# A scan step in another order: fewer places for the projection products, and the first join product at the head of the step

## The chip, the cores and the metric

The kernel runs on the 8 cores of one Trainium2 chip. Each core computes its own 256 of the 2048 tokens and, since a scan needs all tokens ahead of (or behind) its own, also redoes the state part of the scan for the other seven blocks of tokens. No core waits for another. The metric is the device time in microseconds of the slowest core.

## The reference, cut to what matters

```
h = rmsnorm(x); proj = h @ w_in          # 1024 -> 6176: pool input, gates, q, k, v, logits
q, k, v = silu(conv5(q|k|v)); q, k l2-normalised; g, beta from the logits
per head and chunk of the sequence, forward and backward:
  L = strict_lower((beta*k) k^T * decay);  T = inverse(I + L)
  u = T (beta*v);  w = T (beta*k*exp(gc));  a = (q k^T) * decay
  v_new = u - w S;  o = (q*exp(gc)) S + a v_new;  S = S*exp(g_last) + k'^T v_new
y = [pool branch | rmsnorm(o_fwd + o_bwd)] * silu(gates);  out = rmsnorm(x + y @ w_out)
```

## The kernel before, in words

There are four blocks of code, one after the other, with a barrier between them: `stage_first` (norms, the first projections), `stage_beside` (scan steps -1 to 11, projections of k, q and v beside them), `stage_own` (scan steps 12 to 17 with the core's own output, projections of the pool input and gates beside them) and `stage_output`. Each engine has one instruction list, written by hand and executed in order; semaphores tie the lists together.

A scan step handles one chunk of 128 tokens for 8 heads, as two lanes (d = 0, 1) of 4 heads each. In step n three chunks are in work: j = n-1 gets its state update, n gets its inverse joined, e = n+1 gets its triangular matrix made and its small inverses computed. For chunk e the route is this, and it runs over five queues:

1. PE: the gram product k k^T (L1077) into bank A[d].
2. DVE: `lt` = gram * w * decay (L1322), 8 instructions. It also waits for ScalarE's exp of the decay (L1233).
3. SP: store of `lt` to l_rows in HBM (L876), a wait until it has landed (L881), load of its 16x16 diagonal blocks (L884).
4. POOL: `invert_blocks`, forward substitution over the blocks, a chain of small instructions from L1376 to L1388. After a third and after two thirds of it POOL may do splits of projection weights (w_lo, L227) in between.
5. SP: wait for the inverse, stores of the inverted blocks (L918, L920), a wait until they have landed, loads of `tm` (L925) and `x_odd` (L929), the inverse as full rows.
6. PE, in step n = e: the three joins, in which blocks of 16, 32 and 64 rows are combined. Each is a left product (L1007, the last one L991), a mask or copy on DVE (L1295, L1287), a turn (L1019, L1026), a right product (L1052, L1043) and an addition on DVE (L1306). The first left product, `join_left(n, 0)`, waits for `tm` and `x_odd`.

Between the parts of a step stand places, `fill(q)`. `spread()` deals the projection products (L248, 24 to a unit) over them by SHARE. ScalarE, DVE, POOL and SP do at the same place what belongs to a unit that ended there: ScalarE evacuates it and splits the next weights (w_hi, L221), POOL makes w_lo, SP loads further weights (L235) after a wait for a w_lo. Convolutions on DVE (L268) and the finish of a unit on ScalarE come at the next place of CALM.

PE's order in a step: scan_ks (L945), fill 0, gram of e (L1077), fill 1, scan_y (L955), fill 2, join_left 0 (L1007), fill 3, scan_o (L966, L968) and the query gram (L1093) in own steps, join_right 0 (L1052), fill 4, scan_s (L980), fill 5, join_left 1, and so on. DVE's order: scan_r (L1245), `lt` of e, packing of lt of n for the first join (L1278), fills 0 to 2, mask of join 0 (L1295), fill 3 and so on. SP's order: load of v, fill 0, store of lt and load of its blocks, fill 1, load of k, fills 2 and 3, load of the decay rows, fills 4 to 9, then route part 5, then fills 10 to 12. POOL's order: fills 0 to 3, the inversion with fills 4 and 5, 6 and 7 inside, fill 8, the decay mask (L1412) and q scale (L1419), fills 9 to 12.

Of the kernel before, what the change touches and what calls it, by code (L numbers as in the profile page):

```python
# [21 lines left out]
ALU = mybir.AluOpType  # L22
# [151 lines left out]
SHARE = (8, 5, 5, 10, 5, 8, 8, 14, 8, 8, 16, 10, 22)  # L174
# [3 lines left out]
CALM = (0, 4, 6, 8, 11, 12)  # L178
# [685 lines left out]
def step_loads(sp, sh, sc, n, fill):  # L864
# [44 lines left out]
    for q in range(4, 10):  # L909
        fill(q)  # L910
# [20 lines left out]
    for q in range(10, POSITIONS):  # L931
        fill(q)
# [50 lines left out]

def join_left(pe, sh, sc, n, l):

    e, s = n + 1, LEVELS[l]
    if not packed(l):
        for d in range(2):
            pe.wait_ge(sc.joined, lane(n * NL + l, d))
            for u in range(HG):  # L990
# [39 lines left out]
def join_right(pe, sh, sc, n, l):  # L1030

    e = n + 1
    for d in range(2):
        pe.wait_ge(sc.m_out, lane(n * NL + l + 1, d))
        if l:
            pe.wait_ge(sc.turned, lane(n * (NL - 1) + l, d))
        elif is_own(e):
            pe.wait_ge(sc.at_done, lane(own_index(e) + 1, d))
# [25 lines left out]
def step_tensor(pe, sh, sc, n, fill):  # L1064

    j, e = n - 1, n + 1
    if is_step(j):
        scan_ks(pe, sh, sc, j)
    fill(0)
    if is_step(e):  # L1070
        for d in range(2):
            pe.wait_ge(sc.k_in[e % NK][d], (e // NK + 1) * 16)
            if n >= 1:
                pe.wait_ge(sc.m_out, lane(n * NL, d))
            k = sc.k[e % NK][d]
            for u in range(HG):
                last = pe.matmul(quads(sc.A[d])[:, u, :], k[:, u, :], k[:, u, :], start=True, stop=True)  # L1077
            last.then_inc(sc.kk_ps, 1)
    fill(1)
    if is_step(j):  # L1080
        scan_y(pe, sh, sc, j)
    fill(2)
    if is_step(n):
        join_left(pe, sh, sc, n, 0)
    fill(3)
    if is_step(j):
        scan_o(pe, sh, sc, j)
    if is_own(e):
        for d in range(2):
            pe.wait_ge(sc.q_in[d], (own_index(e) + 1) * 16)  # L1090
            pe.wait_ge(sc.joined, lane(n * NL, d))
            for u in range(HG):
                last = pe.matmul(quads(sc.B[d])[:, u, :], sc.k[e % NK][d][:, u, :], sc.q[d][:, u, :], start=True, stop=True)  # L1093
            last.then_inc(sc.kq_ps, 1)
# [5 lines left out]
    fill(5)  # L1100
    if is_step(n):
        join_left(pe, sh, sc, n, 1)
    fill(6)
    if is_step(n):
        join_turn(pe, sh, sc, n, 1)
    fill(7)
    if is_step(n):
        join_right(pe, sh, sc, n, 1)
    fill(8)
# [5 lines left out]
    fill(9)  # L1115
# [3 lines left out]
    fill(10)  # L1119
    if is_step(n):  # L1120
        join_right(pe, sh, sc, n, 2)
    fill(11)
    if is_step(n):
# [8 lines left out]
    fill(12)  # L1132
# [40 lines left out]
def step_scalar(act, sh, sc, n, fill):  # L1173
# [6 lines left out]
    fill(2)  # L1180
    fill(3)
    if is_step(j):
        scan_out(act, sh, sc, j)
    fill(4)
# [8 lines left out]
    fill(5)  # L1193
    fill(6)
    if is_step(n):
        turned_out(act, sh, sc, n, 1)
    fill(7)
    fill(8)
    if is_own(g):
        for d in range(2):  # L1200
            act.wait_ge(sc.gc_in[d], (g + 1) * 16)
            if own_index(g):
                act.wait_ge(sc.qs_done, lane(own_index(g), d))
            act.activation(sc.eb[d][:, :, :], sc.dmat[d][:, :, :], ACT.Exp).then_inc(sc.eb_done, 1)
# [9 lines left out]
    fill(9)  # L1214
    if is_step(n):
        turned_out(act, sh, sc, n, 2)
    fill(10)
    fill(11)
# [9 lines left out]
    fill(12)  # L1228
# [53 lines left out]
def mask_join(dve, sh, sc, n, l):  # L1282
# [12 lines left out]
    dve.tensor_tensor(sc.m_both[:, :, :], sc.A[0][:, 0:256].rearrange("p (u c) -> p u c", u=HG), mask, ALU.mult  # L1295
# [14 lines left out]
def step_vector(dve, sh, sc, n, fill):  # L1310

    j, e = n - 1, n + 1
    if is_step(j):
        scan_r(dve, sh, sc, j)
    if is_step(e):
# [9 lines left out]
    if is_step(n):  # L1325
        pack_rows(dve, sc, n, 0)
    fill(0)
    fill(1)
    fill(2)
    if is_step(n):  # L1330
        mask_join(dve, sh, sc, n, 0)
    fill(3)
    if is_own(e):
        for d in range(2):
            dve.wait_ge(sc.kq_ps, lane(own_index(e) + 1, d))
            dve.tensor_tensor(sc.at[e % 2][d][:, :, :], quads(sc.B[d]), sc.dmat[d][:, :, :], ALU.mult
                              ).then_inc(sc.at_done, 1)
    if is_step(n):
        pack_rows(dve, sc, n, 1)
        add_join(dve, sc, n, 0)  # L1340
    fill(4)
    fill(5)
    if leaves_state(j):
        scan_state(dve, sh, sc, j)
    if is_step(n):
        mask_join(dve, sh, sc, n, 1)
    fill(6)
    fill(7)
    if is_step(n):
        add_join(dve, sc, n, 1)  # L1350
    fill(8)
    fill(9)
    if is_step(n):
        mask_join(dve, sh, sc, n, 2)
    fill(10)
    if is_step(n):
        add_join(dve, sc, n, 2)
    fill(11)
    fill(12)
# [32 lines left out]
def step_pool(pool, sh, sc, n, fill):  # L1392

    e, g = n + 1, n + 2
    def some_fills(second):
        for q in (6, 7) if second else (4, 5):
            fill(q)
# [8 lines left out]
    fill(8)  # L1406
# [14 lines left out]
    for q in range(9, POSITIONS):  # L1421
        fill(q)
# [41 lines left out]
def stage_beside(nc, a, sh, sc):  # L1464
# [5 lines left out]
    convolved, finished, stored_at = (calm_places(ends, n_steps, later) for later in range(3))  # L1470
# [11 lines left out]
    with ExitStack() as es:  # L1482
# [14 lines left out]
        FLIP_AT = TB - CH * H  # L1497
# [16 lines left out]
        with nc.Block() as block:  # L1514
            @block.sync
            def _(sp):
# [12 lines left out]
                for j in stored_at[None]:  # L1529
                    store(sp, j)  # L1530

            @block.scalar
            def _(act):
# [40 lines left out]
                for i, n in enumerate(STEPS_FIRST):  # L1574
                    def fill(q):
# [9 lines left out]
                        for j in stored_at[i, q]:  # L1585
                            store(act, j)
# [29 lines left out]
            def _(pe):  # L1616
                def sums(i, n, part):

                    first, last = squared[i][0], squared[i][-1]
                    units = squared[i][:4] if part == 0 else squared[i][4:]  # L1620
                    pe.wait_ge(sq_done, square_of[last] + 1)
                    if n >= 1:
                        pe.wait_ge(sc.joined, lane(n * NL, 0))
                    for j in units:
                        for c in range(CH):
                            at = (square_of[j] - square_of[first]) * CH + c
# [5 lines left out]
                def flip_sums(n):  # L1632

                    pe.wait_ge(placed, N_PAIRS)
                    pe.wait_ge(sc.joined, lane(n * NL, 0))
# [6 lines left out]
                for i, n in enumerate(STEPS_FIRST):  # L1642
                    def fill(q):
                        fill_products(pe, sh, sc, first_unit, reached, i * POSITIONS + q)
                        if q in (0, 1) and i and squared[i - 1]:
                            sums(i - 1, n, q)
                        if q == 1 and i == place[-1] + 1:
                            flip_sums(n)
                        if q == 3 and i and squared[i - 1]:
                            pe.wait_ge(sums_out, n_groups(i))  # L1650
                        if q == 3 and i == place[-1] + 1:
                            pe.wait_ge(rev_out, 1)

                    step_tensor(pe, sh, sc, n, fill)

            @block.vector
            def _(dve):
                def sums_out_of_psum(i):
# [4 lines left out]
                    dve.tensor_copy(sh.unit_sums[:, s0:s0 + n, :].rearrange("p j c -> p (j c)"), sc.B[0][:, 0:n * CH]  # L1663
# [35 lines left out]
                for i, n in enumerate(STEPS_FIRST):  # L1699
                    def fill(q):  # L1700
                        for j in convolved[i, q]:
                            conv(j)
                        if q == 2 and i and squared[i - 1]:
                            sums_out_of_psum(i - 1)
# [4 lines left out]
                        if q == 2 and i - 1 in place:  # L1709
# [515 lines left out]
```

## Time and profile before

| | us |
|---|---|
| median of 3 runs (1132.73 to 1138.95) | 1133.35 |
| the profiled execution, whole | 1138.46 |
| its span on the slowest core (core 7) | 1136.6 |
| spans of the 8 cores | 1116.4 to 1136.6 |

All numbers of the trace below are core 7's. The profile has each engine's busy time, the waits (who sat idle and what ended it), the chain of waits followed back from the end, timelines, and windows that give busy time and TensorE's granted clock in a stretch. PE is TensorE's matmuls, SP the DMA queue's own engine, SPq, PEq and POOLq are sequencers.

### The profile page before, as it was taken

Reading aid. Unit: us, or ns where it says so; the run is one execution under the profiler, and the core shown is the slowest. Engines: PE = TensorE matmul, PEld = TensorE weight load, DVE = VectorE, ACT = ScalarE, POOL = GpSimd, SP = SyncE. Lnnn points to the kernel's source line nnn. Section 1 sums busy time; section 2 is a strip of 40 time slices with the busy share of each in tenths; the row PEclk is TensorE's granted clock in tenths of the full one; section 3 lists DMA queues with packets and bytes.
Section 4 is the critical chain, followed back from the end, with each engine's and each line's share of the span. In section 5 each row is a group of like instructions: output and inputs, shape, how many; then the busy total and the mean of one; then the engine's idle time right before and its main releaser. Section 6 shows DMA issues by size and latency. Waiting matters only on the chain. (4 is left out here: it accounts for less than half of the span.)

```text
span 1136.6 us, 21969 instructions; the slowest of 8 cores (1116.4 to 1136.6 us)
## 1 busy us (share of the span) xinstructions
PE 970.1 (85%) x8110; PEld 905.0 (80%) x8110; DVE 771.9 (68%) x1495; ACT 621.5 (55%) x1421; POOL 504.1 (44%) x713
## 2 busy tenths in 40 slices
PE   0699999979957799998999989999868987899797
PEld 0398888879957798888899878889867987888675
DVE  2889899888835477678777767778755453553584
ACT  2365656445544366566675667586635544433562
POOL 0444343211146345555564467446537666651010
PEclk9999899999978799999999999899979998899999
DMA  7234432221345654466445645655464465432562
GB/s 241 92 103 122 122 119 68 83 76 57 107 101 126 161 140 115 138 162 181 127 110 167 160 141 162 199 136 148 128 206 144 136 198 128 145 112 69 162 222 98
DMA packets 175993, 153.65 MB, mean 135 GB/s; under 512 B 56064, under 2 KB 143504, under 8 KB 174736
## 3 DMA queue, kind: packets, MB, share of 16 engines
q1 hardware_dynamic: 149984, 138.23, 42.8%
q10 hardware_dynamic: 25904, 14.03, 4.1%
q8 instruction: 65, 1.06, 0.4%
q14 instruction: 40, 0.33, 0.1%
HBM read 115.23 MB, written 36.99 MB: 134 GB/s over the span
## 5 line engine op out<-in xcount | busy, mean ns | idle before, releaser
L227 POOL TENSOR_TENSOR w_lo<-w_raw,w_hi 128x1024 fp32r<-128x1024 f32 x88 | 213.6, 2429 | 340.7 <-ACT w_hi L221 339.0
L268 DVE SCALAR_TENSOR_TENSOR be_acc<-own_raw,vecs_sb,be_acc 128x256 f32<-128x256 f32 x288 | 213.9, 746 | 38.5 <-ACT be_acc L256 30.8
L268 DVE SCALAR_TENSOR_TENSOR fi_acc<-fi_row,vecs_sb,fi_acc 128x256 f32<-128x256 f32 x256 | 168.3, 668 | 26.5 <-ACT fi_acc L256 19.5
L248 PE MATMUL bank<-fi_x_hi,w_hi 128*128 128x260 f32 x512 | 153.9, 301 | 5.0 <-POOL fi_x_lo L518 5.0
L248 PE MATMUL bank<-fi_x_hi,w_lo 128*128 128x260 f32 x512 | 150.0, 293 | 0.0
L248 PE MATMUL bank<-fi_x_lo,w_hi 128*128 128x260 f32 x512 | 149.7, 292 | 0.0
L248 PE MATMUL bank<-x_late_hi,w_hi 128*128 128x260 f32 x384 | 116.8, 304 | 19.0 <-POOL w_lo L227 9.9
L248 PE MATMUL bank<-x_own_hi,w_hi 128*128 128x272 f32 (+1 forms) x384 | 115.9, 302 | 8.3 <-POOL w_lo L227 8.3
L221 ACT ACTIVATE w_hi<-w_raw 128x1024 fp32r<-128x1024 f32 x88 | 93.8, 1066 | 47.8 <-DMA w_raw<-in_w_tiles 47.6
L248 PE MATMUL bank<-x_own_lo,w_hi 128*128 128x272 f32 (+1 forms) x384 | 115.5, 301 | 0.0
L248 PE MATMUL bank<-x_late_hi,w_lo 128*128 128x260 f32 x384 | 115.1, 300 | 0.0
L248 PE MATMUL bank<-x_late_lo,w_hi 128*128 128x260 f32 x384 | 115.1, 300 | 0.0
L248 PE MATMUL bank<-x_own_hi,w_lo 128*128 128x272 f32 (+1 forms) x384 | 114.7, 299 | 0.0
L248 PEld LDWEIGHTS bank<-fi_x_hi,w_hi 128*128 128x128 f32 x512 | 102.2, 200 | 6.1 <-issue 5.8
L248 PEld LDWEIGHTS bank<-fi_x_lo,w_hi 128*128 128x128 f32 x512 | 102.0, 199 | 0.2
L248 PEld LDWEIGHTS bank<-fi_x_hi,w_lo 128*128 128x128 f32 x512 | 101.8, 199 | 0.0
L248 PEld LDWEIGHTS bank<-x_late_hi,w_hi 128*128 128x128 f32 x384 | 76.8, 200 | 21.1 <-POOL w_lo L227 10.3
L1386 POOL TENSOR_TENSOR sc_t_blocks<-sc_t_blocks,sc_product 64x14 f32<-64x14 f32 (+6 forms) x252 | 77.9, 309 | 19.7
L1384 POOL TENSOR_TENSOR sc_product<-sc_l_blocks,sc_t_blocks 64x14 f32<-64x14 f32 (+6 forms) x252 | 75.0, 298 | 18.7
L248 PEld LDWEIGHTS bank<-x_own_hi,w_hi 128*128 128x128 f32 x384 | 73.9, 193 | 10.7 <-POOL w_lo L227 9.4
L1376 POOL TENSOR_SCALAR sc_t_blocks<-sc_l_blocks 64x256 f32<-64x256 f32 x18 | 20.2, 1124 | 138.0 <-DMA sc_l_blocks<-l_rows 137.8
L248 PEld LDWEIGHTS bank<-x_late_lo,w_hi 128*128 128x128 f32 x384 | 76.5, 199 | 1.1
(230 smaller groups left out, 2289.0 us busy)
## 6 DMA issues: line engine op xcount, KB each, us to landing
w_raw<-in_w_tiles SPq DMA_DIRECT2D x88, 512.0 KB, 4.4
sc_k<-kvq_rows SPq DMA_DIRECT2D x36, 256.0 KB, 4.6
sc_dmat<-gc_rows SPq DMA_DIRECT2D x36, 256.0 KB, 5.7
l_rows<-sc_lt SPq DMA_DIRECT2D x36, 256.0 KB, 5.6
sc_tm<-t_rows SPq DMA_DIRECT2D x36, 256.0 KB, 3.8
sc_v<-kvq_rows SPq DMA_DIRECT2D x36, 256.0 KB, 6.3
kvq_rows<-be_acc ACTq DMA_DIRECT2D x69, 128.0 KB, 3.9
kvq_rows<-fi_acc SPq DMA_DIRECT2D x64, 128.0 KB, 3.1
```

Source lines behind the costliest of these rows:

```text
L221: act.activation(sh.w_hi[weight_slot(t)][:, :, :], sh.w_raw[raw_slot(t)][:, :, :], ACT.Copy).then_inc(sh.w_hi_done, 1)
L227: pool.tensor_tensor(sh.w_lo[weight_slot(t)][:, :, :], sh.w_raw[raw_slot(t)][:, :, :], sh.w_hi[weight_slot(t)][:, :, :].bitcast(F32), ALU. ...
L248: last = pe.matmul(bank[:, 0:width], w[:, k, :], v[:, k, part], start=(m == 0), stop=(m == 3 * KT - 1))
L268: dve.scalar_tensor_tensor(acc, row[:, at + tap:at + tap + OWN], sh.conv(x.block, tap, CONV_TILE[x.kind] + x.h), acc, ALU.mult, ALU.add).t ...
L1376: chained(pool.tensor_scalar(t[:, :, :], l_turned[:, :, :].rearrange("q s c -> q c s"), -1.0, None, ALU.mult))
L1384: chained(pool.tensor_tensor(product, l_turned[:, s, s + 1:SUB].unsqueeze(2).broadcast_to(shape), t[:, s, 0:s].unsqueeze(1).broadcast_to(s ...
L1386: chained(pool.tensor_tensor(t[:, s + 1:SUB, 0:s], t[:, s + 1:SUB, 0:s], product, ALU.subtract))
```

## The change

Only the order of a step and what follows from it change; the same products are computed.

- 8 places with shares that sum to 132 stand where 13 with a sum of 127 stood.
- PE: join_left 0 comes directly after scan_ks, ahead of fill 0 and of the gram of e; join_right 0 after scan_y; the query gram after scan_o, into A[d] and no longer B[d].
- DVE: the mask of join 0 comes right after scan_r, ahead of fill 0 and of `lt` of e. The packing of lt for join 0 is done one step earlier, near the step's end.
- The left products of the packed joins go to the upper half of bank B[1] (`left_out`), no longer to A[0], so the first one no longer waits for `lt` of e to be read out of A.
- SP: only fills 4 and 5 stand between the load of decay rows and route part 5; fills 6 and 7 follow it. POOL: fill 4 and fill 5 inside the inversion, fills 6 and 7 after the decay mask.
- The column sums of squared units use columns 256 and up of B[0], all in fill 0.
- `stored_at` is gone: a unit's store is issued at the place where it is finished.

```diff
-SHARE = (8, 5, 5, 10, 5, 8, 8, 14, 8, 8, 16, 10, 22)
+SHARE = (8, 10, 14, 12, 18, 18, 20, 32)
-CALM = (0, 4, 6, 8, 11, 12)
+CALM = (1, 2, 5, 6, 7)
...
-    for q in range(4, 10):
-        fill(q)
+    fill(4)
+    fill(5)
     if is_step(e):
         half = H * NSUB // 2
         sp.wait_ge(sc.t_ready, e + 1)
...
-    for q in range(10, POSITIONS):
+    for q in range(6, POSITIONS):
         fill(q)
...
+def left_out(sc):
+
+    return sc.B[1][:, TB // 2:TB]
...
         if l == 0:
             pe.wait_ge(sc.tm_in[d], (n + 1) * 32)
-            if is_step(e):
-                pe.wait_ge(sc.lt_done, lane(e + 1, d))
-            else:
-                pe.wait_ge(sc.m_out, lane(n * NL, d))
+            if n:
+                pe.wait_ge(sc.joined, lane(n * NL, d))
...
-            last = pe.matmul(sc.A[0][LANE_ROWS[d], u * 64:(u + 1) * 64], sc.lt_pack[d][:, u, :],
+            last = pe.matmul(left_out(sc)[LANE_ROWS[d], u * 64:(u + 1) * 64], sc.lt_pack[d][:, u, :],
...
-def step_tensor(pe, sh, sc, n, fill):
+def step_tensor(pe, sh, sc, n, fill, before_right=lambda: None):
 
     j, e = n - 1, n + 1
     if is_step(j):
         scan_ks(pe, sh, sc, j)
+    if is_step(n):
+        join_left(pe, sh, sc, n, 0)
     fill(0)
     if is_step(e):
...
+        gram(pe, sh, sc, n)
     fill(1)
     if is_step(j):
         scan_y(pe, sh, sc, j)
+    before_right()
+    if is_step(n):
+        join_right(pe, sh, sc, n, 0)
     fill(2)
-    if is_step(n):
-        join_left(pe, sh, sc, n, 0)
-    fill(3)
     if is_step(j):
         scan_o(pe, sh, sc, j)
     if is_own(e):
...
+        query_gram(pe, sh, sc, n)
+    fill(3)
     if is_step(n):
-        join_right(pe, sh, sc, n, 0)
-    fill(4)
+        join_left(pe, sh, sc, n, 1)
     if leaves_state(j):
         scan_s(pe, sh, sc, j)
...
@@ -1312,6 +1318,9 @@
     j, e = n - 1, n + 1
     if is_step(j):
         scan_r(dve, sh, sc, j)
+    if is_step(n):
+        mask_join(dve, sh, sc, n, 0)
+    fill(0)
     if is_step(e):
         for d in range(2):
             dve.wait_ge(sc.d_done, lane(e + 1, d))
...
     if is_step(n):
-        pack_rows(dve, sc, n, 0)
-    fill(0)
+        pack_rows(dve, sc, n, 1)
     fill(1)
...
+    if is_step(e):
+        pack_rows(dve, sc, e, 0)
     if is_step(n):
         add_join(dve, sc, n, 2)
...
     def some_fills(second):
-        for q in (6, 7) if second else (4, 5):
-            fill(q)
+        fill(5 if second else 4)
```

## Rows read from the trace of the kernel before

**Rows 1.** The page's head, and the busy time of each engine over the span

```profile
span 1136.6 us, 21969 instructions; the slowest of 8 cores (1116.4 to 1136.6 us)
PE 970.1 (85%) x8110; PEld 905.0 (80%) x8110; DVE 771.9 (68%) x1495; ACT 621.5 (55%) x1421; POOL 504.1 (44%) x713
```

**Rows 2.** Busy time by windows: stretch and length, engines, PEclk, DMA share, GB/s

```profile
379.20:1032.20 653.00, 585.95 (x5464) 559.01 (x5465) 425.66 (x969) 378.88 (x982) 367.91 (x624) 0.96 0.54 149
...
492.60:527.60 35.00, 33.08 (x317) 31.27 (x318) 26.82 (x64) 22.21 (x53) 18.21 (x35) 1.00 0.57 161
```

**Rows 3.** Waits of PE: who, for whom, total us, times, longest

```profile
PE bank L1007 <- DMA sc_x_odd<-x_rows: 23.4, 8, 7.0
...
PE bank L1007 <- DVE sc_lt_pack L1278: 6.7, 6, 2.0
...
PE bank L1052 <- DVE sc_at L1336: 3.5, 4, 0.9
```

**Rows 4.** Timeline of PE, two steps; start, us, line, names, count, [idle before]

```profile
906.39 1.95 PE L945 MATMUL bank<-sc_state,sc_k 128*128 128x128 f32 x16
909.06 1.95 PE L1077 MATMUL bank<-sc_k 128*128 128x128 f32 x16
...
917.72 0.69 PE L1007 MATMUL bank<-sc_tm,sc_lt_pack 128*64 128x64 f32 x16
...
958.41 1.12 PE L1007 MATMUL bank<-sc_tm,sc_lt_pack 128*64 128x64 f32 x16 [5.41 <-DMA sc_x_odd<-x_rows]
```

**Rows 5.** Timeline of DVE, start of the step at 906

```profile
910.21 2.16 DVE L1322 SCALAR_TENSOR_TENSOR sc_lt<-bank,tables,sc_dmat 128x128 f32<-128x128 f32 x8 [0.56 <-ACT sc_dmat L1233]
```

**Rows 6.** Chain of waits, 914 to 960: start, us, what

```profile
917.66 5.86 DMA l_rows<-sc_lt
...
923.94 3.49 DMA sc_l_blocks<-l_rows
...
927.50 1.11 POOL sc_t_blocks L1376
...
941.85 0.61 POOL sc_x_blocks L1388
942.54 2.43 POOL w_lo L227
944.98 0.33 SPq L235
...
946.36 3.66 DMA x_rows<-sc_x_blocks
950.04 0.38 SPq L925
...
951.73 6.33 DMA sc_x_odd<-x_rows
```

**Rows 7.** One line's transfers (L876, the store of lt): issue to landing

```profile
DMA to landing us min/median/max: 2.7/5.6/10.1
```

**Rows 8.** Granted clock (third number from the end) by windows, around two idles

```profile
379.20:387.90 8.70, 8.69 (x58) 8.09 (x58) 3.43 (x9) 1.87 (x5) 0.00 (x0) 0.51 0.58 162
...
958.40:964.50 6.10, 6.09 (x39) 5.98 (x40) 0.42 (x1) 1.33 (x2) 2.35 (x1) 0.50 0.75 253
...
417.00:422.00 5.00, 4.93 (x58) 4.69 (x59) 2.74 (x8) 2.78 (x7) 1.15 (x1) 1.00 0.67 220
```

**Rows 9.** Timeline of PE at the change of blocks and in the last steps

```profile
834.63 3.75 PE L945 MATMUL bank<-sc_state,sc_k 128*128 128x128 f32 x16 [12.80 <-PEq L1514]
...
843.91 0.69 PE L1007 MATMUL bank<-sc_tm,sc_lt_pack 128*64 128x64 f32 x16
```

**Rows 10.** Timeline of PE, the last step and the head after it

```profile
1025.04 1.95 PE L945 MATMUL bank<-sc_state,sc_k 128*128 128x128 f32 x16
...
1032.21 0.69 PE L1007 MATMUL bank<-sc_tm,sc_lt_pack 128*64 128x64 f32 x16 [2.09 <-DMA sc_x_odd<-x_rows]
...
1054.04 1.95 PE L945 MATMUL bank<-sc_state,sc_k 128*128 128x128 f32 x16
```

More of the change, by code:

```diff
@@ L989, in join_left @@
             pe.wait_ge(sc.joined, lane(n * NL + l, d))
+            if is_own(e):
+                pe.wait_ge(sc.at_done, lane(own_index(e) + 1, d))
+            elif is_step(e):
+                pe.wait_ge(sc.lt_done, lane(e + 1, d))
             for u in range(HG):
@@ L1061, in turn_rows, with gram, query_gram @@
     last.then_inc(done, 1)
-def step_tensor(pe, sh, sc, n, fill):
+def gram(pe, sh, sc, n):
+    e = n + 1
+    for d in range(2):
+        pe.wait_ge(sc.k_in[e % NK][d], (e // NK + 1) * 16)
+        if n >= 1:
+            pe.wait_ge(sc.m_out, lane(n * NL, d))
+        k = sc.k[e % NK][d]
+        for u in range(HG):
+            last = pe.matmul(quads(sc.A[d])[:, u, :], k[:, u, :], k[:, u, :], start=True, stop=True)
+        last.then_inc(sc.kk_ps, 1)
+def query_gram(pe, sh, sc, n):
+    e = n + 1
+    for d in range(2):
+        pe.wait_ge(sc.q_in[d], (own_index(e) + 1) * 16)
+        pe.wait_ge(sc.lt_done, lane(e + 1, d))
+        for u in range(HG):
+            last = pe.matmul(quads(sc.A[d])[:, u, :], sc.k[e % NK][d][:, u, :], sc.q[d][:, u, :], start=True, stop=True)
+        last.then_inc(sc.kq_ps, 1)
+def step_tensor(pe, sh, sc, n, fill, before_right=lambda: None):
     j, e = n - 1, n + 1
@@ L1068, in step_tensor @@
         scan_ks(pe, sh, sc, j)
+    if is_step(n):
+        join_left(pe, sh, sc, n, 0)
     fill(0)
     if is_step(e):
[L1071 to L1078, printed above, removed]
+        gram(pe, sh, sc, n)
     fill(1)
@@ L1088, in step_tensor @@
     if is_own(e):
[L1089 to L1094, printed above, removed]
+        query_gram(pe, sh, sc, n)
+    fill(3)
     if is_step(n):
-        join_right(pe, sh, sc, n, 0)
-    fill(4)
+        join_left(pe, sh, sc, n, 1)
     if leaves_state(j):
         scan_s(pe, sh, sc, j)
[L1100 to L1103, printed above, removed]
     if is_step(n):
         join_turn(pe, sh, sc, n, 1)
-    fill(7)
+    fill(4)
     if is_step(n):
         join_right(pe, sh, sc, n, 1)
-    fill(8)
     if leaves_state(n):
@@ L1114, in step_tensor @@
             turn_rows(pe, sh, sc, d, sc.k[n % NK], sc.kT_ps)
-    fill(9)
+    fill(5)
     if is_step(n):
@@ L1118, in step_tensor @@
         join_turn(pe, sh, sc, n, 2)
-    fill(10)
+    fill(6)
     if is_step(n):
         join_right(pe, sh, sc, n, 2)
-    fill(11)
-    if is_step(n):
         for d in range(2):
@@ L1131, in step_tensor @@
             turn_rows(pe, sh, sc, d, sc.v, sc.vT_ps)
-    fill(12)
+    fill(7)
 def scan_z(act, sh, sc, n):
@@ L1192, in step_scalar @@
                            blocks(sc.tm[n % 2][d][:, :, :], s, 1), ACT.Copy).then_inc(sc.t_packed, 1)
-    fill(5)
-    fill(6)
+    fill(2)
+    if is_step(j):
+        scan_out(act, sh, sc, j)
+    fill(3)
     if is_step(n):
         turned_out(act, sh, sc, n, 1)
[L1197 to L1204, printed above, removed]
+    fill(4)
     if leaves_state(n):
@@ L1213, in step_scalar @@
             last.then_inc(sc.kd_done, 1)
-    fill(9)
+    if is_own(g):
+        for d in range(2):
+            act.wait_ge(sc.gc_in[d], (g + 1) * 16)
+            if own_index(g):
+                act.wait_ge(sc.qs_done, lane(own_index(g), d))
+            act.activation(sc.eb[d][:, :, :], sc.dmat[d][:, :, :], ACT.Exp).then_inc(sc.eb_done, 1)
+    fill(5)
     if is_step(n):
         turned_out(act, sh, sc, n, 2)
-    fill(10)
-    fill(11)
+    fill(6)
     if is_step(n):
@@ L1227, in step_scalar @@
             last.then_inc(sc.vp_done, 1)
-    fill(12)
+    fill(7)
     if is_step(g):
@@ L1294, in mask_join @@
         dve.wait_ge(sc.join_ps, lane(n * NL + l if l else (n - 1) * NL + NL - 1, 1))
-    dve.tensor_tensor(sc.m_both[:, :, :], sc.A[0][:, 0:256].rearrange("p (u c) -> p u c", u=HG), mask, ALU.mult
+    dve.tensor_tensor(sc.m_both[:, :, :], left_out(sc).rearrange("p (u c) -> p u c", u=HG), mask, ALU.mult
                       ).then_inc(sc.m_out, 2)
@@ L1325, in step_vector @@
     if is_step(n):
-        pack_rows(dve, sc, n, 0)
-    fill(0)
+        pack_rows(dve, sc, n, 1)
     fill(1)
+    if is_step(n):
+        add_join(dve, sc, n, 0)
     fill(2)
-    if is_step(n):
-        mask_join(dve, sh, sc, n, 0)
-    fill(3)
     if is_own(e):
@@ L1335, in step_vector @@
             dve.wait_ge(sc.kq_ps, lane(own_index(e) + 1, d))
[L1336 removed]
+            dve.tensor_tensor(sc.at[e % 2][d][:, :, :], quads(sc.A[d]), sc.dmat[d][:, :, :], ALU.mult
                               ).then_inc(sc.at_done, 1)
+    fill(3)
     if is_step(n):
[L1339 to L1342, printed above, removed]
+        mask_join(dve, sh, sc, n, 1)
     if leaves_state(j):
         scan_state(dve, sh, sc, j)
[L1345 to L1348, printed above, removed]
+    fill(4)
     if is_step(n):
         add_join(dve, sc, n, 1)
[L1351 to L1352 removed]
+    fill(5)
     if is_step(n):
         mask_join(dve, sh, sc, n, 2)
[L1355 removed]
+    fill(6)
+    if is_step(e):
+        pack_rows(dve, sc, e, 0)
     if is_step(n):
         add_join(dve, sc, n, 2)
[L1358 to L1359 removed]
+    fill(7)
 def invert_blocks(pool, sc, e, between):
@@ L1420, in step_pool @@
                                ).then_inc(sc.qs_done, 1)
-    for q in range(9, POSITIONS):
+    for q in range(6, POSITIONS):
         fill(q)
@@ L1468, in stage_beside @@
     NROW, NACC, NTURN = 3, 5, 4
-    convolved, finished, stored_at = (calm_places(ends, n_steps, later) for later in range(3))
+    convolved, finished = (calm_places(ends, n_steps, later) for later in range(2))
     step_of = {j: place[0] if place else n_steps - 1 for place, units in finished.items() for j in units}
@@ L1528, in _ @@
                     step_loads(sp, sh, sc, n, fill)
-                for j in stored_at[None]:
+                for j in finished[None]:
                     store(sp, j)
@@ L1584, in fill @@
                             finish(j)
-                        for j in stored_at[i, q]:
+                        for j in finished[i, q]:
                             store(act, j)
@@ L1616, in _, with sums @@
             def _(pe):
-                def sums(i, n, part):
+                def sums(i):
                     first, last = squared[i][0], squared[i][-1]
-                    units = squared[i][:4] if part == 0 else squared[i][4:]
                     pe.wait_ge(sq_done, square_of[last] + 1)
-                    if n >= 1:
-                        pe.wait_ge(sc.joined, lane(n * NL, 0))
-                    for j in units:
+                    for j in squared[i]:
                         for c in range(CH):
-                            at = (square_of[j] - square_of[first]) * CH + c
+                            at = SUMS_AT + (square_of[j] - square_of[first]) * CH + c
                             ins = pe.matmul(sc.B[0][:, at:at + 1], sq[:, squared[i].index(j), c * P:(c + 1) * P],
@@ L1644, in fill, with before_right @@
                         fill_products(pe, sh, sc, first_unit, reached, i * POSITIONS + q)
[L1645 to L1649, printed above, removed]
+                        if q == 0 and i and squared[i - 1]:
+                            sums(i - 1)
+                        if q == 0 and i == place[-1] + 1:
+                            flip_sums()
+                    def before_right():
+                        if i and squared[i - 1]:
                             pe.wait_ge(sums_out, n_groups(i))
-                        if q == 3 and i == place[-1] + 1:
+                        if i == place[-1] + 1:
                             pe.wait_ge(rev_out, 1)
-                    step_tensor(pe, sh, sc, n, fill)
+                    step_tensor(pe, sh, sc, n, fill, before_right)
             @block.vector
@@ L1700, in fill @@
                     def fill(q):
+                        if q == 0 and i and squared[i - 1]:
+                            sums_out_of_psum(i - 1)
                         for j in convolved[i, q]:
                             conv(j)
-                        if q == 2 and i and squared[i - 1]:
-                            sums_out_of_psum(i - 1)
                         if q == 4 and i in place:
@@ L1708, in fill @@
                             place_query_sums(i)
-                        if q == 2 and i - 1 in place:
+                        if q == 0 and i - 1 in place:
                             norms(place.index(i - 1))
```

17 lines of the change are left out of this document (4 added, 13 removed).

## The prediction

> **What bounds the kernel now.** I read the page's head first: PE is busy 970 of 1136.6 us, no other engine over 70% [rows 1]. The change touches only the scan steps, so I next cut out the stretch from the first join product of step 0 to that of step 17, 17 steps. It lasts 653.0 us, 38.4 a step; PE is busy 586.0 of it, 34.5 a step, and idle 67 us. In one step nearly without waits it is busy 33.1 of 35.0 [rows 2]. So PE's own work is the floor, some 34 us a step, and waits add 4.
>
> The waits of PE say which: 23.4 us in 8 waits of the first left join product for x_odd, 6.7 us for the packed rows, 3.5 us of the right product for the query gram's reader [rows 3]. The largest one is the end of the route that makes the small inverses. I followed it once through all queues. The gram starts at 909.06, DVE has lt at 912.37 [rows 4, 5]; the store of lt lands at 923.5, the blocks at 927.4, POOL inverts until 942.5, the stores land at 950.0, x_odd lands at 958.06 and the product starts at 958.41, after 5.41 us of idle PE [rows 4, 6]. From gram to product that is 49.4 us, longer than a step. It costs little before, because the gram stands early in step n-1 and the product some 9 us further down in step n (917.72 against 909.06 in the same step [rows 4], a quiet one): a step plus that distance is what the route may take.
>
> **The change, part by part.**
>
> The new order makes a ring. PE does join_left(n, 0) ahead of the gram of n+1, and DVE the mask of join 0 ahead of lt of n+1. The gram of n+1 starts the route at whose end join_left(n+1, 0) waits. So the next step's head can't come sooner than one whole route after this one's: the 9 us of distance become about minus 1.6 us, the product itself and fill 0. The period of a step is now the larger of PE's work and this ring. I add up the ring:
>
> - join_left 0: 0.6 us, as a 0.69 us block that overlaps its follower [rows 4].
> - fill 0: 8/132 of a step's products. Before it is 8/127, and ks and fill 0 together take 909.06 - 906.39 = 2.67 us, of which ks 1.7 by its block less the overlap; 1.0 us stays [rows 4].
> - gram to end of lt: 3.3 us (909.06 to 912.37), with nothing late but 0.56 us of exp [rows 4, 5]. I take 3.4.
> - store of lt: 5.9 us on the chain here, 2.7 to 10.1 with median 5.6 over 36 issues [rows 6, 7]. Before, it follows v, weights and tm loads by few us; in the ring these are at least 5 us old. I take 4.7, between the median and the fastest; bounds 3.6 and 5.9.
> - load of blocks with its issue: 3.9 us (923.57 to 927.50) [rows 6]. I take 3.8.
> - inversion: 15.0 us (927.50 to 942.46), one weight split of 2.4 inside it [rows 6]. The mean of this pair of rows over the 17 steps is 15.0 too. The share of products inside it is 35/127 before and 36/132 after (fills 4 and 5 count 18 each), so it stays.
> - inverse to the first load of tm: 4.6 us (945.43 to 950.04) [rows 6]; the mean of such pairs is 4.2, taken.
> - loads of tm and x_odd: 8.0 us (950.04 to 958.06) here, mean 6.6, taken. Then 0.35 us until PE starts [rows 4, 6], and 0.5 us for small lateness of SP (a weight load of fill 0 ahead of the store).
>
> Sum: 0.6 + 1.0 + 3.4 + 4.7 + 3.8 + 15.0 + 4.2 + 6.6 + 0.8 = 40.1 us, against 34.5 us of PE work. Every step ends in an idle of over 5 us at its head.
>
> That idle costs more than itself. After 6.9 us of idle PE runs 8.7 us at a granted clock of 0.51, after 5.41 us of idle 6.1 us at 0.50, which is 1.2 GHz, while after an idle of 1.3 us it stays at 1.00, 2.4 GHz [rows 8]. At 0.50 the join product takes 1.12 and not 0.69 us [rows 4]. What stands right behind the idle is the ring's own part: join_left, fill 0, gram. Doubled, they add 0.5 + 1.0 + about 1.6 = 3.1 us; with the clock coming back midway I take 1.9. Period 42.0 us.
> On the clock the Trainium skill, "TensorE: Matmul & The Clock Gate", Part 1, says that the throttled state is the default and that activity releases it; by that rule every one of the heads is cold, and the sum has nearer 3.1 than 1.9. The trace agrees as far as it has such idles.
>
> What the change takes away is hidden now. The wait for packed rows (6.7 us), for the query gram's reader (3.5 us) [rows 3], and SP's wait for a weight split ahead of the inverse's stores (2.43 + 0.33 + waits, 942.46 to 945.43 = 3.0 us; the same happens in 7 of 18 steps) [rows 6] all go. The last is in the ring and already left out of the sum. The first two lie in PE's work and only lengthen the idle at the head. Fewer, larger places cost or give nothing that isn't covered by that idle: work moved to DVE, ScalarE and POOL at fills 6 and 7 has over 5 us to be done before the head. If that cover were gone, a DVE convolution late at the head would hold lt directly.
>
> Now the sum. Of 17 intervals 16 have the ring. The one over the barrier between the two blocks is 47.3 us before, with 12.8 us of barrier [rows 9]; the route is long done there. After, join_left comes right behind ks, so the interval holds the rest of step 11, the barrier and a cold ks: about 49.5. 16 x 42.0 + 49.5 = 721.5, less 653.0 is +68.5 us. The start doesn't move: the first product waits for the first route either way. The end does: after the last first-join PE has 21.8 us to the next ks (1032.21 to 1054.04), and will have the whole step, 29.0 less the 2.09 wait and ks, 25.2, plus 1.5 cold: +4.9 [rows 10]. Together +73.4 on the profiled 1138.46: 1211.9. The median of the runs is 5.1 lower, so **1207 us**.
>
> **The rivals.**
>
> *A shorter ring.* If the DMAs find emptier queues, store of lt 3.6, blocks 3.3, inverse to tm 3.8, loads 6.0 and no lateness of SP, the ring is 37.2 us; with a half-cold head 38.5. Then 16 x 38.5 + 49.5 = 665.5, +12.5 + 3.5 = +16: 1149. For it: bytes per us fall with the longer step. Against: most of the load lies where it lay, behind the tm loads. The Trainium skill, "DMA: Bandwidth & Descriptors", Latency and other measured facts, says a lighter HBM load makes the fixed part of a transfer smaller; that speaks for this rival, and the spread of 2.7 to 10.1 us of one line fits it [rows 7].
>
> *A cold ring.* No relief (5.9) and a head cold throughout (3.1): 44.4, 44.6 with a split more in the inversion now and then; 16 x 44.6 + 50.5 = 764, +111 + 6 = +117: 1250.
>
> *Faster.* The ring closes below PE's work: then PE is the bound at 35.0 us a step, as in the quiet window [rows 2], the listed waits are gained, 16 x 35.0 + 49.5 = 609.5, -43.5 + 3.5 = -40: 1093. It decides at a ring of 37.2 us; that needs all five DMA legs near their fastest and a warm head at once. Against: gram to product took 49.4 here [rows 4], and only one step in 17, after the barrier, took under 37.
>
> *No change in effect*, in that the order on PE stays apart from the data: the ring exists by the two in-order lists alone, so only a ring by chance at 37.2 to 38.4 gives it.
>
> **How the numbers follow.** Forecast (1180 to 1230) 0.55; cold ring 0.20; shorter ring 0.14; within 0.5% of before, which is about what a measurement of this kernel can tell from no change, 0.05; faster 0.06. The range leaves out the last two and the outer edge of the cold ring: 1149 to 1258. Slower by over 0.5% has 0.89.
>
> **What would show it.** PE's wait at L1007 for x_odd in some 16 steps, 5 us and more each, against 8 waits before; granted clock 0.5 at every head; a step period over 40 us; hardly a wait for packed rows or the query gram's reader; inverse stores right behind the inversion. It is wrong if the route from gram to x_odd takes under 36 us in most steps, or if DVE's lt is held by convolutions and not by the gram.

## The result, and the profile after

The changed kernel takes 1238.05 us (median of 4 runs, from 1236.25) against 1133.04 us (from 1132.17) for the kernel before: a ratio of 1.0887, interval 1.0849 to 1.0926. It is slower, as forecast, but by more than the 1207 us that I named: inside the range of 1149 to 1258, outside the 1180 to 1230 to which I gave 0.55. One of the four runs took 1268.55 us in a slower state of the chip that every kernel here falls into now and then; ratios with an interval leave such runs out, medians don't.

The page's head of the changed kernel, and its engines' busy time; they answer to [rows 1]:

```profile
span 1236.3 us, 21983 instructions; the slowest of 8 cores (1217.4 to 1236.3 us)
...
PE 1011.4 (82%) x8110; PEld 949.7 (77%) x8110; DVE 775.6 (63%) x1495; ACT 621.9 (50%) x1420; POOL 509.2 (41%) x713
```

The same 8110 matmul records keep PE busy 41 us longer, while the other engines are busy as before. The waits of PE, against [rows 3]:

```profile
PE bank L1014 <- DMA sc_x_odd<-x_rows: 120.6, 17, 18.8
...
PE bank L945 <- PEq L1515: 13.2, 1, 13.2
```

The first left join product (now L1014) waits for x_odd in 17 steps for 120.6 us, where it was 8 steps and 23.4 us. Of these, 18.8 and 7.0 us stand ahead of the very first one and so outside the ring. The waits for packed rows and for the query gram's reader are gone. The stretch from the first to the last of these products, by windows, with the columns of [rows 2]:

```profile
371.10:1130.10 759.00, 637.04 (x5495) 613.83 (x5496) 428.45 (x978) 380.91 (x979) 370.75 (x624) 0.85 0.46 129
```

It is 759.0 us long where it was 653.0: 44.6 us a step and not 38.4. In PE's own account these 106 us are 55 more of idle (122 against 67) and 51 more of work, with the granted clock at 0.85 and not 0.96. That is not a split of causes: the step is as long as the ring, and slow work that stands outside the ring only takes the place of idle. What the low clock costs inside it is worked out further down. One step on PE's timeline, without its projection products:

```profile
418.30 1.12 PE L1014 MATMUL bank<-sc_tm,sc_lt_pack 128*64 128x64 f32 x16 [9.86 <-DMA sc_x_odd<-x_rows]
421.25 5.11 PE L1625 MATMUL bank<-consts_sb,be_sq 128*128 128x1 f32 x24
426.23 3.76 PE L1077 MATMUL bank<-sc_k 128*128 128x128 f32 x16
431.31 1.95 PE L955 MATMUL bank<-sc_r,sc_xm 128*128 128x128 f32 x16
...
457.76 1.95 PE L945 MATMUL bank<-sc_state,sc_k 128*128 128x128 f32 x16
464.34 0.93 PE L1014 MATMUL bank<-sc_tm,sc_lt_pack 128*64 128x64 f32 x16 [4.63 <-DMA sc_x_odd<-x_rows]
```

From one join product to the next there are 46.0 us. After the idle come, in this order, the join product, fill 0, 12 column sums (24 records, since a product of this type has two in the trace; 5.1 us) and the gram, which takes 3.76 us where it took 1.95 [rows 4]. DVE can make lt only from what the gram has done. So the sums are in the ring. SP's part of the same step:

```profile
429.53 2.08 SPq L876 DMA_DIRECT2D l_rows<-sc_lt  x2
433.56 0.86 SPq L884 DMA_DIRECT2D sc_l_blocks<-l_rows  x2
...
454.98 0.86 SPq L918 DMA_DIRECT2D t_rows<-sc_t_blocks  x2
...
457.78 0.38 SPq L925 DMA_DIRECT2D sc_tm<-t_rows  x1
```

And POOL's, where the blocks had landed at 437.7 and the inversion started at 439.7, behind a weight split that had waited for ScalarE, which had waited for PE (first line):

```profile
432.40 2.18 ACT L1150 ACTIVATE sc_r<-bank,tables 128x128 f32<-128x128 f32 x8 [5.53 <-PE bank L955]
...
437.39 2.35 POOL L227 TENSOR_TENSOR w_lo<-w_raw,w_hi 128x1024 fp32r<-128x1024 f32 x1 [26.16 <-ACT w_hi L221]
439.70 1.25 POOL L1378 TENSOR_SCALAR sc_t_blocks<-sc_l_blocks 64x256 f32<-64x256 f32 x1
```

I took the same differences from all 17 steps of the slowest core (core 6 here, core 7 before), as for the forecast; the gram counts from its first weight load, 0.1 us ahead of its products:

| part of the ring, us | forecast | changed kernel |
|---|---|---|
| first join product to gram (join, fill 0, sums) | 1.6 | 4.5 |
| gram to end of lt | 3.4 | 4.6 |
| low clock in these two | 1.9 | (inside them) |
| SP late, store of lt | 0.5 + 4.7 | 0.1 + 3.2 |
| load of blocks | 3.8 | 3.8 |
| POOL late | 0 | 1.9 |
| inversion | 15.0 | 16.2 |
| inverse to first load of tm | 4.2 | 3.3 |
| loads of tm and x_odd | 6.6 | 6.2 |
| to the start of the product | 0.3 | 0.9 |
| sum | 42.0 | 44.7 |

The last 0.9 holds the one interval over the barrier, where x_odd had long landed; elsewhere it is 0.3.

### The profile page after: what moved, and what is told of

Read it like the earlier page. It is cut to its first block and busy times, and to the rows that moved or that the text cites. A ratio compares the mean times of both kernels' runs of the same rounds, so it can differ in the third digit from the quotient of the medians.

```text
span 1236.3 us, 21983 instructions; the slowest of 8 cores (1217.4 to 1236.3 us)
## 1 busy us (share of the span) xinstructions
PE 1011.4 (82%) x8110; PEld 949.7 (77%) x8110; DVE 775.6 (63%) x1495; ACT 621.9 (50%) x1420; POOL 509.2 (41%) x713
## 5 line engine op out<-in xcount | busy, mean ns | idle before, releaser
L268 DVE SCALAR_TENSOR_TENSOR be_acc<-own_raw,vecs_sb,be_acc 128x256 f32<-128x256 f32 x288 | 207.4, 724 | 55.9 <-ACT be_acc L256 48.0
L268 DVE SCALAR_TENSOR_TENSOR fi_acc<-fi_row,vecs_sb,fi_acc 128x256 f32<-128x256 f32 x256 | 175.6, 698 | 19.0 <-ACT fi_acc L256 12.0
L1014 PE MATMUL bank<-sc_tm,sc_lt_pack 128*64 128x64 f32 x576 | 32.1, 271 | 121.6 <-DMA sc_x_odd<-x_rows 120.6
L1014 PEld LDWEIGHTS bank<-sc_tm,sc_lt_pack 128*64 128x64 f32 x576 | 26.8, 177 | 127.3 <-issue 124.3
L248 PE MATMUL bank<-x_own_hi,w_hi 128*128 128x272 f32 (+1 forms) x384 | 118.5, 309 | 0.0
L248 PE MATMUL bank<-x_own_hi,w_lo 128*128 128x272 f32 (+1 forms) x384 | 117.4, 306 | 0.0
L1546 ACT ACTIVATE own_raw<-bank 128x260 f32<-128x260 f32 (+1 forms) x72 | 28.9, 401 | 125.0 <-PE bank L248 121.2
L1388 POOL TENSOR_TENSOR sc_t_blocks<-sc_t_blocks,sc_product 64x14 f32<-64x14 f32 (+6 forms) x252 | 82.1, 326 | 19.7
L248 PEld LDWEIGHTS bank<-x_late_hi,w_hi 128*128 128x128 f32 x384 | 79.8, 208 | 10.6 <-issue 9.6
L1386 POOL TENSOR_TENSOR sc_product<-sc_l_blocks,sc_t_blocks 64x14 f32<-64x14 f32 (+6 forms) x252 | 77.7, 308 | 18.7
```

What stands on the lines that cost most here:

```text
L248: last = pe.matmul(bank[:, 0:width], w[:, k, :], v[:, k, part], start=(m == 0), stop=(m == 3 * KT - 1))
L268: dve.scalar_tensor_tensor(acc, row[:, at + tap:at + tap + OWN], sh.conv(x.block, tap, CONV_TILE[x.kind] + x.h), acc, ALU.mult, ALU.add).t ...
L1014: last = pe.matmul(left_out(sc)[LANE_ROWS[d], u * 64:(u + 1) * 64], sc.lt_pack[d][:, u, :], blocks(sc.tm[n % 2][d][:, :, :], s, 0)[:, u], ...
L1386: chained(pool.tensor_tensor(product, l_turned[:, s, s + 1:SUB].unsqueeze(2).broadcast_to(shape), t[:, s, 0:s].unsqueeze(1).broadcast_to(s ...
L1388: chained(pool.tensor_tensor(t[:, s + 1:SUB, 0:s], t[:, s + 1:SUB, 0:s], product, ALU.subtract))
L1546: act.activation(row[j % NROW][:, 0:w], sc.Z[j % 2][:, 0:w], ACT.Copy)
```

## The experiments

**The ring opened.** The changed kernel, with the first join product and its mask behind the gram and lt. Column sums wait for the addition of the last join, which the product's own wait had covered.

```diff
     if is_step(j):
         scan_ks(pe, sh, sc, j)
-    if is_step(n):
-        join_left(pe, sh, sc, n, 0)
     fill(0)
     if is_step(e):
         gram(pe, sh, sc, n)
     fill(1)
+    if is_step(n):
+        join_left(pe, sh, sc, n, 0)
     if is_step(j):
         scan_y(pe, sh, sc, j)
...
-    if is_step(n):
-        mask_join(dve, sh, sc, n, 0)
     fill(0)
...
     if is_step(n):
+        mask_join(dve, sh, sc, n, 0)
         pack_rows(dve, sc, n, 1)
```

> The changed kernel with one thing moved back: the first join product of step n stands behind the gram of n+1 and fill 1, ahead of scan_y, and its mask on DVE behind lt. Places, shares, banks, packing and SP's and POOL's order stay as changed. The ring theory: the route from gram to x_odd takes 39 us and now has a step plus 3 us, so the step falls from 44.6 to 36 to 37 us; 17 steps give back 16 x 8 = 128 us, 1110 to 1125 us, below the kernel before. The rival, that the eight large places or the new order on SP and POOL cost the time: it stays over 1200 us.

Measured: ratio 1.0049 to before (1.0007 to 1.0091), 1150.8 us against 1142.9 on this chip. Of the 8.9% only 0.5% stays, so the closed ring, with all that stands in it, is nearly the whole loss. The further gain that I expected (1110 to 1125 us) did not come; the step is 39.3 us long. PE's waits of this kernel:

```profile
PE bank L1014 <- DMA sc_x_odd<-x_rows: 46.4, 11, 7.9
...
PE bank L248 <- POOL w_lo L227: 9.7, 3, 5.0
```

The product still waits for x_odd, 46.4 us in 11 steps: the route took 43.4 us from gram to landing, where I had taken the 39 us of the changed kernel. POOL's lateness (2.0 us) and the inversion (16.1) are the same there. What grew is the store of lt (5.1 against 3.2 us, and SP starts it 1 us later), lt itself (done 5.6 after the gram's start, against 4.6) and the loads (6.9 against 6.2), with the DMA engines busy 0.53 of the stretch and not 0.46.

**The ring alone.** The kernel before with bank and packing of the change, once without and once with the join product at the head. The 13 places and SP's and POOL's order stay.

> The kernel before with one part of the change alone: left products of the packed joins in the upper half of B[1], rows for join 0 packed a step ahead, query gram into A. The order of the step, the 13 places and SP and POOL stay as before. Ring theory: this part costs nothing; it removes the waits for packed rows (6.7 us) and for the reader of the query gram (3.5 us), of which part comes back as waits for x_odd: ratio 0.993 to 1.0. Rival, that bank and packing are what slows the changed kernel: clearly over 1.0.

> The kernel before with bank and packing of the change (ratio 0.999) and one move more: join_left 0 to the head of the step on PE and its mask ahead of lt on DVE. The 13 places, their shares and the order of SP and POOL stay. Ring theory: closing the ring does it by itself. Its parts by the changed kernel's trace: join 1.1, fill 0 2.0, half of the column sums in 8 steps (1 on average), gram to lt 4.6, store 3.2, blocks 3.8, inversion started at once 0.1 and 15.0 long, SP late 1.2, stores 3.3, loads 6.2, start 0.3: 41.8 us a step against 38.4, 16 x 3.4 + 5 to 10 at the ends: 60 to 65 us, ratio 1.05 to 1.06. The rest up to 1.089 is then POOL's late start, the other half of the sums and the longer inversion. Rival, that the move needs the large places to do harm: 1.00.

The edit of the second on top of the first:

```diff
         scan_ks(pe, sh, sc, j)
+    if is_step(n):
+        join_left(pe, sh, sc, n, 0)
     fill(0)
...
     fill(2)
-    if is_step(n):
-        join_left(pe, sh, sc, n, 0)
     fill(3)
...
         scan_r(dve, sh, sc, j)
+    if is_step(n):
+        mask_join(dve, sh, sc, n, 0)
     if is_step(e):
...
     fill(2)
-    if is_step(n):
-        mask_join(dve, sh, sc, n, 0)
     fill(3)
```

Measured: bank and packing 0.999 (0.9954 to 1.0027), with the ring 1.0634 (1.0552 to 1.0716). One product and its mask moved cost 6.4%. PE's waits with the ring:

```profile
PE bank L1014 <- DMA sc_x_odd<-x_rows: 108.9, 17, 15.0
```

The step is 43.1 us, 1.3 over the expectation. Here half of the sums stand behind the gram, and POOL is late by 0.4 us only.

**Work taken out of the ring.** Three edits of the changed kernel: the column sums (and what DVE does with them) at fill 1 instead of fill 0; fill 0 with its sums ahead of the join product; POOL starting the inversion after fill 1, SP sending the inverse off ahead of fill 4.

```diff
-                        if q == 0 and i and squared[i - 1]:
+                        if q == 1 and i and squared[i - 1]:
                             sums(i - 1)
```

> The changed kernel with the column sums of squared units (20 to 24 small products, 4.3 to 5.1 us at the low clock, in 8 steps) in fill 1 and no longer in fill 0, on PE and DVE. If they are a link of the ring that my sum left out: 8 x 4 = 32 us less, 1206 us. If the ring is set by the DMAs and POOL alone: 1238 us, no change.

Measured: 1.0679 (1.0633 to 1.0724), 2.1% less than the changed kernel, some 24 us of the 32 expected. POOL's lateness grew from 1.9 to 2.8 us in this run, which took part of the gain back.

```diff
-    if is_step(n):
-        join_left(pe, sh, sc, n, 0)
     fill(0)
+    if is_step(n):
+        join_left(pe, sh, sc, n, 0)
     if is_step(e):
         gram(pe, sh, sc, n)
```

> The changed kernel with fill 0 and its sums ahead of the first join product, which still stands ahead of the gram. The ring loses fill 0 (about 2 us at the low clock, 17 steps) and the sums (4 us, 8 steps): 34 + 33 = 67 us, less some for a gram that is nearer to the idle: 1175 to 1185 us. If what PE does between join and gram is not in the ring: no change.

DVE's fill 0 moves ahead of the mask in the same way, and the sums get the wait for the last addition, as in the opened ring. Measured: 1.0419 (1.0373 to 1.0465), 4.7% or 53 us less, as expected. From join to gram there are now 1.0 us, and the step is 41.4.

```diff
     def some_fills(second):
-        fill(5 if second else 4)
+        fill(3 if second else 2)
 
-    for q in range(4):
+    for q in range(2):
         fill(q)
```

> The changed kernel, ring and order on PE and DVE untouched, with POOL starting the inversion after fills 0 and 1 (fills 2 and 3 inside it, 4 to 7 behind it) and SP sending the inverse off ahead of fills 4 and 5. In the changed kernel POOL starts the inversion 1.9 us after its blocks have landed, on average (up to 7.9), held by a weight split of fill 2 or 3; before it was 0.1. If that lateness is a link of the ring: 1.9 us and part of the 1.2 us by which the inversion grew, in 16 steps, 30 to 45 us less than 1238. If POOL's order doesn't matter: no change. Against it: splits that now come after the inversion can leave PE waiting for w_lo in the last six steps.

Measured: 1.0636 (1.0567 to 1.0704), 2.5% or 28 us less, just under what was expected. POOL is late by 0.1 us in every step and the inversion takes 14.5. The warning came true as well:

```profile
PE bank L1012 <- DMA sc_x_odd<-x_rows: 50.8, 11, 8.1
...
PE bank L248 <- POOL w_lo L227: 16.8, 5, 7.2
```

The waits for x_odd fall to 50.8 us, but PE now waits for weights, which the changed kernel hardly did.

**The same extra work on either side of the product.** 24 products of k with itself (48 records in the trace) into bank A, thrown away, ahead of the first join product or right behind it.

```diff
+        if n and is_step(e):
+            for d in range(2):
+                pe.wait_ge(sc.m_out, lane(n * NL, d))
+            for r in range(24):
+                pe.matmul(quads(sc.A[r % 2])[:, r // 2 % HG, :], sc.k[n % NK][r % 2][:, r // 2 % HG, :],
+                          sc.k[n % NK][r % 2][:, r // 2 % HG, :], start=True, stop=True)
         join_left(pe, sh, sc, n, 0)
```

> The changed kernel with 24 more products (128x128, about 5.2 us, into bank A, results thrown away) between scan_ks and the first join product of steps 1 to 16. They fill most of the idle of 8 us. If the low clock behind the idle is a link of the ring: join, fill 0, sums and gram run at full clock, 2.7 us less in each of 16 steps and 2 us more in 8, with 8 us given back where the idle was shorter than the products: about 1188 us, although more is computed. If the clock costs nothing, since DMAs and POOL set the ring: 1238 to 1250 us.

> The changed kernel with the same 24 thrown-away products as in the kernel that filled the idle ahead of the join, but right behind the first join product, between it and the gram. PE has 8 us of idle in a step to take them. Ring theory: here they stand in the ring, at the low clock at least in part, so each step grows by 5 to 10 us, 16 x 6 = 96 us at the least, 1330 to 1380 us. If idle PE time absorbs them, wherever they stand: 1238 us or less, as the run with them ahead of the join (ratio 1.068).

Measured: ahead of it 1.0681 (1.0611 to 1.0752), behind it 1.1508 (1.1436 to 1.158). More work made the kernel faster by 2.1% in one place and slower by 6.2% in the other, next to it. PE's timeline with the work ahead:

```profile
581.06 5.52 PE L1102 MATMUL bank<-sc_k 128*128 128x128 f32 x48
587.31 0.69 PE L1014 MATMUL bank<-sc_tm,sc_lt_pack 128*64 128x64 f32 x16 [0.72 <-DMA sc_x_odd<-x_rows]
```

and behind:

```profile
1056.53 1.12 PE L1014 MATMUL bank<-sc_tm,sc_lt_pack 128*64 128x64 f32 x16 [5.31 <-DMA sc_x_odd<-x_rows]
1057.58 6.68 PE L1103 MATMUL bank<-sc_k 128*128 128x128 f32 x48
```

Ahead, the idle shrinks to 0.72 us here and the product runs at full clock (0.69 us). I expected 50 us of this and got 23: in 5 of the 16 steps the head still ran at the low clock (gram to lt near 5 us), and where the idle had been short the work came in its place. Behind, I expected at least 96 us and got some 70: the block runs its first part at the low clock and the sums, fill 0 and gram after it at the full one (gram to lt 3.7 and not 4.6 us), so it gives back part of its price. Both sizes were off, as I read it, for the same reason: the ring's own products are cheap or dear by what PE did ahead of them.

**Ring open and POOL early, and a larger distance.** Neither has an edit that isn't above, but for the second's order on PE: scan_ks, gram, fills 0 and 1, scan_y, join_left 0, fill 2, join_right 0.

> The kernel with the opened ring (ratio 1.005 to before) and POOL's and SP's order of the run before this one. If the missing gain of the opened ring is POOL's late start (2.0 us a step there): 1.005 less 2 to 3%, about 0.98. If it was the larger places as such, or the clock: no change from 1.005.

> As the run before, with the distance made larger still: gram of n+1 right after scan_ks, ahead of fill 0; column sums in fill 1; first join product after scan_y, fill 2 between it and its right product. From gram to the join of the same step about 6.5 us instead of 3, so the route may take 35 + 6.5 = 41.5 us and takes 39 to 43: PE's own work is the bound in most steps, 35 to 36 us a step, ratio 0.96 to 0.98. If the route isn't what bounds it any more: no better than the run before.

Measured: 1162.1 us against 1141.9, 1.018 by the medians, for the first, and 1.0146 (1.0059 to 1.0232) for the second. I had expected a gain from both, and both lost. The route did its part: in the second the product waits for x_odd in 2 steps only. For the second the other branch of the expectation holds, no better than the first within the noise: the route is not what bounds them any more. Where the first one loses is told by windows from join product to join product, steps 0 to 11 and 12 to 17, and by the later ones of the kernel before:

```profile
380.90:801.20 420.30, 393.59 (x3600) 378.39 (x3599) 303.04 (x674) 272.95 (x697) 231.19 (x397) 0.93 0.54 149
851.00:1052.70 201.70, 165.28 (x1541) 158.24 (x1541) 96.91 (x235) 85.50 (x222) 116.06 (x191) 0.91 0.48 134
...
843.90:1032.20 188.30, 164.59 (x1539) 156.95 (x1539) 94.57 (x233) 85.84 (x226) 118.45 (x192) 0.95 0.51 145
```

Of some 20 us by which the traced execution is longer, 13.4 lie in the last five intervals (201.7 against 188.3) and 2.9 in the first eleven (420.3 against 417.4); the rest is at the barrier and at the start. In the last five PE is busy as before, but idle 36.4 us and not 23.7, with 4 weight splits a step on POOL where the first eleven have 3. Two idles stand out, of 14.0 and 8.6 us. The longer one, followed back:

```profile
PE bank L1045 <- DVE sc_m_last L1291: 14.0, 1, 14.0
...
992.10 2.37 POOL w_lo L227
994.49 0.33 SPq L235
...
995.87 4.62 DMA sc_dmat<-gc_rows
...
1001.05 0.39 ACT ow_row L1754
...
1009.90 0.44 DVE sc_m_last L1291
1010.38 1.97 PE bank L1045 x16
```

POOL now does a weight split inside the inversion, SP waits for it ahead of the load of the decay rows, ScalarE waits for these rows with its exp and is late with a row of the pool branch, DVE works on that row for 8 us, and only then copies what PE waits for. The idle of 8.6 us ended when ScalarE was free again, after 10.1 us of wait for the same rows. So POOL's early start pays while the ring is the bound and costs more than it brings when it isn't. That these late rows make the loss is read from the trace; it was not undone by itself.

**A version that beats both.** The kernel before, SP sending the inverse off ahead of fills 8 and 9, without and with the change's bank and packing.

```diff
-    for q in range(4, 10):
+    for q in range(4, 8):
         fill(q)
...
-    for q in range(10, POSITIONS):
+    for q in range(8, POSITIONS):
         fill(q)
```

> The kernel before with SP sending the inverse off ahead of fills 8 and 9 (4 to 7 stay ahead). In 7 of 18 steps SP held the inverse back by 3 us for a weight split behind the inversion. The route gets 1.2 us shorter on average; PE waits 23 us for x_odd in 8 steps, so 8 to 15 us less where it binds: ratio 0.988 to 0.995. If the weight loads that now come later hold up PE: 1.0 or more.

> The kernel before with both: bank and packing of the change, and SP's earlier inverse. If the two gains add, since one takes PE's waits for DVE and the other the waits for x_odd: ratio 0.98 to 0.99. If each only uncovers the other's wait: no better than the better of the two.

Measured: alone 0.9949 (0.9915 to 0.9983), both 0.9884 (0.9838 to 0.993), 1128.0 us against 1142.5 on that chip: small gains, with both intervals below 1. SP's part alone makes x_odd early and then PE waits for packed rows:

```profile
PE bank L1007 <- DVE sc_lt_pack L1278: 15.4, 9, 5.5
```

With the rows packed a step ahead that wait is gone and little of the other is left:

```profile
PE bank L248 <- POOL w_lo L227: 10.9, 6, 4.3
...
PE bank L1014 <- DMA sc_x_odd<-x_rows: 8.7, 3, 5.6
```

Two waits stood behind each other at one product. SP's order alone cuts the waits for x_odd from 23.4 to 7.1 us, but those for packed rows grow from 6.7 to 15.4. The packing alone removes the latter and leaves 19.7 us for x_odd. It brought nothing measurable, SP's order 0.5%, both 1.2%. That the two together bring more than their sum is not shown: the intervals are as wide as the difference. The change's packing did no harm and was perhaps a good part, carried under by the order it came with.

## Why the prediction was right, and where it was short

**The ring.** Right, and shown: opened it takes back all but 0.5%, and closed in the kernel before it costs 6.4% by itself. The route from gram to x_odd takes 39.2 us on average, the waits for x_odd stand ahead of all 16 join products of the ring, and those for packed rows are gone. Three signs came a little weaker than named: 5 of the 16 waits are under 5 us (2.4 to 4.6), 2 of the 16 periods are just under 40 us (39.2 and 39.8), and the join product ran at a granted clock of 0.50 in 15 of 17 steps.

**Its length.** 42.0 us forecast; the 16 intervals without the barrier come to (759.0 - 49.6) / 16 = 44.3. The step that failed is the second term, "fill 0: 1.0 us". I priced its projection products and passed over what else the change's fill 0 holds, although the diff puts it there: 10 or 12 column sums in seven steps (4.3 or 5.1 us each time at the low clock, 2.9 once when it came back midway) and 2 or 4 in two more, on average some 2 us a step. Taking them out gave back 24 us, most of the 31 us by which the forecast was short.

The second miss is POOL: I kept its start at "no lateness" and the inversion at 15.0 since the share inside it stays. But fills 0 to 3 ahead of it hold 44/132 of the products and not 28/127, so a split that waits for PE now stands in front of the blocks: 1.9 us, and 1.2 more inside. An earlier start brought 28 us.

Against these, the transfers were faster than I took them: SP's lateness, the store of lt, the inverse to the first load of tm and the loads come to 12.8 us and not 16.0. The store of lt alone fell to 3.2 us, below my fastest bound of 3.6. In the step at 418 the load of v is issued 16.6 us ahead of it (412.90 to 429.53), where in the step at 909 it was 1 us, and the DMA engines (share second from the end) are half as busy while it runs, first after, then before:

```profile
429.50:433.60 4.10, 4.10 (x37) 3.98 (x35) 3.38 (x11) 1.20 (x5) 0.00 (x0) 0.88 0.41 128
...
917.20:923.60 6.40, 5.53 (x65) 5.10 (x64) 2.38 (x6) 2.98 (x9) 2.38 (x1) 1.00 0.80 239
```

The Trainium skill, "DMA: Bandwidth & Descriptors", Latency and other measured facts, has a smaller fixed part under lighter load, and the trace agrees in direction, 3.2 against 5.9 us. It is in part luck that the sum was no further off: by the table, terms too short by 5.9 us a step stand against terms too long by 3.2.

**The low clock.** Right, and for the parts that I had priced right in size too. In six ring steps without column sums, first join product to end of lt takes 6.7 us; in the same steps of the run with thrown-away products ahead of the join, where the heads are at full clock, it takes 4.9. That is 1.8 us against the 1.9 of the forecast. The sums, which I had left out, are dearer there too: ten of them take 4.3 us at the low clock and 2.3 at the full one. The Trainium skill, "TensorE: Matmul & The Clock Gate", Part 1, has activity as what releases the clock, and the run with thrown-away products ahead of the join agrees: 0.69 and not 1.12 us for the product, 2.1% off the time.

**The ends.** The barrier interval was 49.6 us (forecast 49.5). The end grew by 2.9 us, from 21.8 to 24.8 between the last first-join product and the last scan_ks (forecast 4.9). The start came 8.1 us sooner on these two cores, where I had it unmoved. 106.0 + 2.9 - 8.1 = 100.8, against 99.7 us between the two spans.

**The rivals.** The shorter ring had its cause right (lighter queues, the 3.2 us above) and the wrong outcome, as the unseen parts outweighed it. The cold ring at 1250 us is nearer to the 1238 measured than my 1207, but by a sum with other terms: it had no relief of the transfers and no sums. A ring below PE's work never appeared.

## What to carry to other kernels

Before moving an instruction across another in an in-order list, follow both to where they meet again, over all queues: here two moves of 0.7 us turned a route with 9 us of slack into a ring that sets the step. List everything that stands between the two ends on each engine, small side jobs too. And look for waits that stand behind each other at one instruction: after one fix, see which of them ends last now.

## What I had not expected of the hardware

Work that nobody needs made the kernel faster. 24 products, 5.5 us of PE at full clock, ahead of the wait in 16 steps took 2.1% off, since in 11 of these steps what followed ran at 2.4 and not 1.2 GHz; the same products behind the wait added 6.2%. And a record of a column sum (128x1, two to a sum) took 0.35 us at the low clock where its median was 0.25 before, so even products with next to no data are dear there: 12 sums, 24 records, take 5.1 us.
